# Projections of a recurrent mixer in rounds of four PSUM banks, with the low parts on VectorE

## The diff under test

The products of k and v run in rounds of four banks, with two sets of banks in turn; a half of the tokens takes two rounds over the same inputs. A round of w or a uses the fourth bank of the set that comes next. The subtraction of an input's low part moves from GpSimd to VectorE, the ring of inputs grows to 14, and a slot is taken by the order in which slots come free. VectorE turns out of PSUM, without the copy `hid`. The work of ScalarE and VectorE for taking round r stands in their streams behind the last input that can be made before round r ends. Raw weights have three tiles, and the first four tiles of k's weights are split at the end of the feed-forward.

```diff
                 load_ahead(sp, ahead, s_ahead)
+                sp.wait_ge(s_wlo, 2 * FT)
+                for k in range(2, READY):
+                    sp.dma_start(next_raw[k], next_w[k * P:(k + 1) * P, :]).then_inc(s_next, 16)
...
+                act.wait_ge(s_up, 2 * FT)
+                act.wait_ge(s_ahead, 16 * len(ahead))
+                act.wait_ge(s_next, 16 * (READY - 2))
+                for k in range(READY):
+                    act.copy(n_hi[:, k, :], next_raw[k]).then_inc(s_nexthi, 1)
                 act.wait_ge(s_alo, FT)
...
+                def split_next(k):
+                    dve.wait_ge(s_nexthi, k + 1)
+                    dve.tensor_tensor(n_lo[:, k, :], next_raw[k], f32(n_hi[:, k, :]), ALU.subtract)
+                split_next(0)
+                split_next(1)
                 inverse_by_token(dve, s_std, by_token, idn, diag, s_diag)
+                split_next(2)
+                split_next(3)
...
-    RX, RY, RS, LEAD = 12, 4, 4, 3
-    groups = [("k", 0), ("w", 0), ("k", 1), ("w", 1), ("v", 0), ("a", 0), ("v", 1), ("a", 1)]
+    RX, RY, RS, RW = 14, 4, 4, 3
+    gens = [("k", 0), ("w", 0), ("k", 1), ("w", 1), ("v", 0), ("a", 0), ("a", 1), ("v", 1)]
+    rounds = [("k", 0, 0), ("k", 0, 1), ("w", 0, None), ("k", 1, 0), ("k", 1, 1), ("w", 1, None),
+              ("v", 0, 0), ("a", 0, None), ("v", 0, 1), ("a", 1, None), ("v", 1, 0), ("v", 1, 1)]
...
+        of_gen = [[r for r, (job, hf, _part) in enumerate(rounds) if (job, hf) == gen] for gen in gens]
+        slot, freed, ends = [], [], [0] * RX
+        for g, k in steps:
+            i = min(range(RX), key=lambda q: ends[q])
+            slot.append(i)
+            freed.append(ends[i])
+            ends[i] = KT * of_gen[g][-1] + k + 1
+        split_at = {KT * gens.index(("v", 0)) + k: KT * of_gen[gens.index(("k", 1))][-1] + k + 1 for k in range(KT)}
+        def count_before(r):
+            return sum(1 for n in range(len(steps)) if max(freed[n], split_at.get(n, 0)) < KT * (r + 1))
+        takes = {}
+        for r in range(len(rounds)):
+            takes.setdefault(count_before(r) - 1, []).append(r)
+        banks, users = [], {}
+        sets = 0
+        for job, hf, part in rounds:
+            if part is None:
+                banks.append([4 * (sets % 2) + 3])
+            else:
+                banks.append([4 * (sets % 2) + i for i in range(4)])
+                sets += 1
+        left, turns, stored = {}, {}, {}
+        emitted = 0
+        for r, (job, _hf, _part) in enumerate(rounds):
+            for i in banks[r]:
+                emitted += 2 if job == "w" else 1
+                left[r, i] = emitted
+                if job in wide:
+                    stored[r, i] = len(stored)
                 if job != "v":
+                    turns[r, i] = len(turns) + 1
...
+                for n in range(READY, READY + RW):
+                    load(n)
...
+                for n in range(READY + RW, KT + RW):
+                    sp.wait_ge(s_wlo, n - RW - READY + 1)
                     load(n)
-                m = 0
-                for g, (job, hf) in enumerate(groups):
-                    if (job, hf) == ("k", 1):
-                        for n in range(KT + 2, KT + LEAD):
-                            load(n)
-                    if (job, hf) == ("v", 0):
-                        for n in range(KT + LEAD, 2 * KT):
-                            load(n)
-                    for i in banks[g] if job in wide else ():
-                        if job == "k":
-                            sp.wait_ge(s_turn, turns[g, i])
-                            dst = key[hf * HALF // CH:(hf + 1) * HALF // CH, :, i, :].rearrange("c p t -> p c t")
-                            sp.dma_start(dst, chunks(out[:, m % RS, :])).then_inc(s_st[m % RS], 16)
-                        m += 1
-                for i, t in enumerate((hw, ha)):
-                    sp.wait_ge(s_turn, turns[4 * i + 3, 7])
-                    sp.dma_start(key[:, :, KT + i, :].rearrange("c p t -> p c t"), chunks(t[:, :])).then_inc(s_hid, 16)
+                sp.wait_ge(s_llo, 1)
+                sp.dma_start(lw[:, :, :], io["a1"].rearrange("(k p) n -> p k n", p=P)).then_inc(s_lw, 16)
+                for r in range(4):
+                    store(r)
+                for n in range(KT + RW, 2 * KT):
+                    sp.wait_ge(s_wlo, n - RW - READY + 1)
+                    load(n)
+                for r in range(4, len(rounds)):
+                    store(r)
...
+                def take(r):
+                    job, hf, _part = rounds[r]
+                    act.wait_ge(s_pe, KT * (r + 1))
+                    for i in banks[r]:
                         if job in wide:
+                            m = stored[r, i]
+                            if m < KEYS + RS:
+                                after(act, s_st[m % RS], 16 * (m // RS))
                             else:
+                                act.wait_ge(s_put[m % RS], 16 * ((m - KEYS) // RS))
+                            act.copy(out[:, m % RS, :], ps[:, i, :]).then_inc(s_ev, 1)
                         else:
+                            dst = low[:, hf * HALF:(hf + 1) * HALF]
+                            if job == "w":
+                                act.activation(dst, ps[:, i, :], ACT.Tanh).then_inc(s_ev, 1)
+                                act.activation(ps[:, i, :], ps[:, i, :], ACT.Tanh).then_inc(s_ev, 1)
+                            else:
+                                act.wait_ge(s_hid, 16)
+                                act.copy(dst, ps[:, i, :]).then_inc(s_ev, 1)
...
+                uppers = 0
+                for n, (g, k) in enumerate(steps):
+                    job, hf = gens[g]
+                    j = KT * (wide.get(job, 0) - 1) + k
+                    if hf == 0 and j >= READY:
+                        act.wait_ge(s_w[j % RW], 16 * ((j - READY) // RW + 1))
+                        if job == "v":
+                            act.wait_ge(s_pe, split_at[n])
+                        act.copy(w_hi[:, k, :], raw[j % RW]).then_inc(s_whi, 1)
+                    if k == 0 and job in "wa" and hf == 0:
+                        act.wait_ge(s_lw, 16 * ("wa".index(job) + 1))
+                        if job == "a":
+                            act.wait_ge(s_pe, KT * (of_gen[gens.index(("w", 1))][-1] + 1))
+                        act.copy(l_hi[:, :, :], lw[:, :, :]).then_inc(s_lhi, 1)
+                    if n == 0:
+                        act.wait_ge(s_own, 2)
+                    if g == 0:
+                        act.wait_ge(s_hn, k + 1)
+                    after(act, s_lo, n - RY + 1)
+                    act.activation(y[:, n % RY, :], hn[:, k, hf * HALF:(hf + 1) * HALF], ACT.Copy,
+                                   scale=own[:, mix_of[job] - 1, k:k + 1]).then_inc(s_sc, 1)
+                    upto = n if n in takes else n - 1
+                    while uppers <= upto:
+                        upper(uppers)
+                        uppers += 1
+                    for r in takes.get(n, ()):
+                        take(r)
...
-                def lower(n):
-                    pool.wait_ge(s_hi, n + 1)
-                    pool.tensor_tensor(x_lo[:, n % RX, :], y[:, n % RY, :], f32(x_hi[:, n % RX, :]),
-                                       ALU.subtract).then_inc(s_lo, 1)
...
+                def lower(n):
+                    dve.wait_ge(s_hi, n + 1)
+                    dve.tensor_tensor(x_lo[:, slot[n], :], y[:, n % RY, :], f32(x_hi[:, slot[n], :]),
+                                      ALU.subtract).then_inc(s_lo, 1)
...
+                    if n < KT - 2:
+                        norm(n + 2)
+                    j = KT * (wide.get(job, 0) - 1) + k
+                    if hf == 0 and j >= READY:
+                        dve.wait_ge(s_whi, j - READY + 1)
+                        dve.tensor_tensor(w_lo[:, k, :], raw[j % RW], f32(w_hi[:, k, :]), ALU.subtract).then_inc(s_wlo, 1)
                     if k == 0 and job in "wa" and hf == 0:
+                        dve.wait_ge(s_lhi, "wa".index(job) + 1)
+                        dve.tensor_tensor(l_lo[:, :, :], lw[:, :, :], f32(l_hi[:, :, :]), ALU.subtract).then_inc(s_llo, 1)
+                    upto = n if n in takes else n - 1
+                    while lowers <= upto:
+                        lower(lowers)
+                        lowers += 1
+                    if n == 2 * KT:
 
                         dve.memset(own_rstd[:, :], 0.0).then_inc(s_pick, 1)
                         for q in range(BLOCKS):
@@ -1216,39 +1252,45 @@
                             dve.wait_ge(s_pick, q + 1)
                             dve.scalar_tensor_tensor(own_rstd[:, c_ - lo:e_ - lo], rstd[:, c_:e_], pick[:, q:q + 1],
                                                      own_rstd[:, c_ - lo:e_ - lo], ALU.mult, ALU.add).then_inc(s_pick, 1)
+                    for r in takes.get(n, ()):
+                        turn(r)
...
+                last = {}
```

(190 more changed lines are left out.)

## The program it belongs to

```python
def mix(i):
    return h + d_prev * mu[0, i] + d_next * mu[1, i]
k = f32(mix(1) @ w_rkv[1])
v = f32(mix(2) @ w_rkv[2])
xw, xa = mix(3), mix(4)
lw = einsum(tanh(einsum(xw, w1)), w2)      # rank 64, two directions
la = einsum(einsum(xa, a1), a2)
```

## Where the time went without the edit

| what | value |
|---|---|
| median of three runs | 2109.13 us |
| profiled execution, its span | 2111.36 us, 2109.6 us |
| first and last matmul of the stage that the change acts on | 955.2 and 1208.3 us |
| matmuls in it, each 128x128 by 512 | 864 |
| matmuls in 600 to 700 us, at a granted clock of 1.00 | 433 |
| matmuls in 1130 to 1210 us, at 0.91 | 277 |

### One profiled run, no edit

How to read it: one execution, slowest core, us unless ns; L and a number is a source line. 1 busy time by engine, 2 the same in 40 slices (tenths; PEclk the granted TensorE clock), 3 DMA queues, 4 the chain that set the end, 5 groups by cost and what they waited for, 6 DMA issues and landing times. The chain is left out here.

```text
span 2109.6 us, 30210 instructions; the slowest of 8 cores (2084.9 to 2109.6 us)
## 1 busy us (share of the span) xinstructions
PE 1750.6 (83%) x12797; PEld 1453.2 (69%) x12797; DVE 1054.8 (50%) x1438; ACT 653.7 (31%) x1052; POOL 511.7 (24%) x356
## 2 busy tenths in 40 slices
PE   2989999999999999978598936688888863598698
PEld 1777787788888887757476734466666753598697
DVE  6554324343443425368978522545545517743454
ACT  4323212121222212134545302334444343112243
POOL 2152322332223312102425441211111106300000
PEclk9987799999999999988798956577777875559899
DMA  5142211221022210233232080011111101112794
GB/s 180 32 123 58 60 26 34 60 61 40 21 60 60 60 40 21 61 80 102 48 86 64 35 270 31 12 30 23 24 24 24 37 11 35 45 23 73 238 301 155
DMA packets 193064, 146.05 MB, mean 69 GB/s; under 512 B 91823, under 2 KB 173871, under 8 KB 192930
## 3 DMA queue, kind: packets, MB, share of 16 engines
q1 hardware_dynamic: 187634, 126.42, 21.6%
q0 software_dynamic: 5296, 17.71, 2.6%
HBM read 124.10 MB, written 19.99 MB: 68 GB/s over the span
## 5 line engine op out<-in xcount | busy, mean ns | idle before, releaser
L108 PE MATMUL f_up<-l_x_hi,f_w_hi 128*128 128x512 f32 x704 | 284.9, 405 | 3.7 <-DVE f_t L891 3.7
L109 PE MATMUL f_up<-l_x_lo,f_w_hi 128*128 128x512 f32 x704 | 284.1, 403 | 0.0
L110 PE MATMUL f_up<-l_x_hi,f_w_lo 128*128 128x512 f32 x704 | 283.8, 403 | 0.0
L882 DVE TENSOR_TENSOR f_up<-f_up,l_rstd 128x1024 f32<-128x1024 f32 x44 | 54.1, 1230 | 291.4 <-PE f_up L110 291.4
L108 PEld LDWEIGHTS f_up<-l_x_hi,f_w_hi 128*128 128x128 f32 x704 | 136.5, 194 | 36.6 <-issue 4.5
L110 PEld LDWEIGHTS f_up<-l_x_hi,f_w_lo 128*128 128x128 f32 x704 | 136.4, 194 | 32.3
L109 PEld LDWEIGHTS f_up<-l_x_lo,f_w_hi 128*128 128x128 f32 x704 | 136.5, 194 | 32.3 <-issue 0.3
L108 PE MATMUL f_dn<-f_a_hi,f_wo_hi 128*128 128x512 f32 x352 | 140.6, 399 | 15.2 <-DVE l_h L905 8.4
L784 POOL TENSOR_TENSOR f_w_lo<-l_ff_w,f_w_hi 128x1024 fp32r<-128x1024 f32 x42 | 107.5, 2579 | 180.2 <-ACT f_w_hi L711 180.2
L719 ACT ACTIVATE f_t<-f_up,l_taps 128x1024 f32<-128x1024 f32 x44 | 53.1, 1207 | 314.7 <-DVE f_up L882 314.7
L109 PE MATMUL f_dn<-f_a_lo,f_wo_hi 128*128 128x512 f32 x352 | 139.2, 396 | 0.0
(11 more groups left out here) (550 smaller groups left out, 3719.5 us busy)
## 6 DMA issues: line engine op xcount, KB each, us to landing
l_ff_w<-ffn_in SPq DMA_DIRECT2D x44, 512.0 KB, 7.5
l_ff_w<-ffn_in SPq DMA_DIRECT2D x22, 1024.0 KB, 12.7
f_wo<-ffn_out SPq DMA_DIRECT2D x11, 1024.0 KB, 6.0
l_ff_wo<-ffn_out SPq DMA_DIRECT2D x11, 1024.0 KB, 15.1
l_mix_w<-w_rkv SPq DMA_DIRECT2D x16, 512.0 KB, 4.1
fn_x<-fnet_fold SPq DMA_DIRECT2D x8, 512.0 KB, 6.2
fn_xr<-x_feat SPq DMA_DIRECT2D x8, 512.0 KB, 4.9
scr_h<-l_h SPq DMA_DIRECT2D x8, 512.0 KB, 3.8
```

Source lines behind the costliest of these rows:

```text
L108: pe.matmul(out, whi, xhi, start=first, stop=False)
L109: pe.matmul(out, whi, xlo, start=False, stop=False)
L110: return pe.matmul(out, wlo, xhi, start=False, stop=last)
L882: dve.tensor_tensor(flat, flat, rstd[:, :], ALU.mult).then_inc(s_scl, 1)
```

## Timing with the edit

The kernel now needs 0.67% more time.

The kernel after takes 2124.11 us in the median of 20 runs, against 2109.86 us for the kernel before in as many. The ratio is 1.0067 (95% interval 1.005 to 1.0084): 0.7% slower, about 14 us. Some executions of every kernel run at a lower clock on one or both dies and take longer by some per cent: medians are over all runs, ratios over the others alone. The profiled execution took 2120.29 us; the span of its slowest core is 2118.6 us.

The account below looks back on a forecast made before the run. TensorE, waiting for late-turned banks, was to bound the stage: 200 us of work plus 71 of stops, first round, later start and slow clock, 271 against 253; emptying 3 us later made 21 more, 2130 us, range 2098 to 2152.

Parts of the forecast that it names:

- The places of the stops: TensorE waits for the small rounds' banks: 20 us in k's second half, 21, 7 and 4 ahead of v's first three rounds.
- VectorE relieved by work taken on: VectorE's second addition per input, slowed from 0.75 to 1.85 us by GpSimd's subtraction, loses that slowing when the subtraction moves.
- The size: Whole kernel: 21 us more than before, from a stage of about 271 us against 253 and later emptying of its last banks.
- The two shorter stops: TensorE's waits before v's second and third rounds: 7 and 4 us.
- The first round: Start of the stage: the first round runs at the pace of VectorE's inputs, costing 8 us.
- The last banks: End of the stage: its last four banks empty 3 us later.
- 200 of work: The stage's 864 matmuls at the feed-forward's pace, 433 in 100 us: 200 us of TensorE work.
- 8 for slow clock after the stops: TensorE runs at slow clock after each stop in the stage, 8 us together.
- The later start: Start of the stage: it begins 3 us later.
- The other side: VectorE and ScalarE reach the bank turns in time, four stops of 52 us vanish: 2079 us; faster by over 1%: 0.15.

## Review

### Why the prediction was right

The kernel after was forecast to be slower, at 2130 us between 2098 and 2152, and took 2124.1.

**Main cause.** The change lets small rounds (w and a, one PSUM bank each) use the fourth bank of the set that the next wide round needs, but puts the emptying and turning of that bank behind the last input that VectorE can make in the meantime. TensorE takes its work in order: it runs the first nine matmuls of the round, in three banks, and then stands in front of the fourth until VectorE has made up to eight more inputs that the waiting matmul does not need. The trace after shows four such stops, 20.5, 19.2, 4.2 and 2.3 us, 46.2 together. With the small rounds emptied and turned earlier in the streams of ScalarE and VectorE, and nothing else changed, the stops were 4.0 us and the kernel 0.9856 of the time of before, where the change as it stands is 1.0067. The place of that emptying and turn costs about 45 us, more than the rest of the change brings (about 30).

The Trainium skill, in "PSUM — Partial Sum Buffer", section "Engine vs sequencer instructions", says that matmuls start and complete in program order; the trace agrees, as the nine matmuls of round four (k, second half) in three free banks are followed by 20.55 us of idle time, though the input of the tenth was the same as that of the nine.

**The places of the stops, right.** The prediction counted in which place of VectorE's stream each bank is turned and when TensorE wants it, and got 20, 21, 7 and 4 us. Measured: 20.5, 19.2, 4.2, 2.3. It needed only the pace of an input, 2.05 us, from single durations in the trace before; in the trace after VectorE's inputs there follow each other at 2.05 us. The 0.6 us that it estimated for a subtraction is less than the 0.69 measured, but instructions overlap a little, and from start to start a subtraction takes 0.6 (1016.79 to 1017.39).

**VectorE relieved by work taken on, right.** The prediction held that the subtraction on GpSimd slows VectorE's second addition from 0.75 to 1.85 us. After the move the addition takes 0.752 us in the median, and VectorE's busy time in the stage fell from 198.5 to 164.0 us although it does 64 subtractions of 0.69 us more. With that one part alone put into the kernel before, VectorE was busy 166.8 us and the kernel took 0.995 of its time; with the subtraction put back on GpSimd in the kernel after, the ratio was 1.0211 in place of 1.0067. The Trainium skill, in "SBUF — State Buffer", section "Who interferes with whom", says that a VectorE instruction with two SBUF inputs contends with a GpSimd instruction that reads SBUF. The trace of the kernel after with the subtraction back on GpSimd agrees: the addition from 1039.05 takes 1.84 us in place of 0.75 while GpSimd's subtraction runs from 1039.08 for 1.26 us, and the addition from 1024.89, with no subtraction beside it, takes 0.75.

**The size, too large by half.** The forecast was 21 us, measured were about 14. Three terms were too big. The two shorter stops: 11 us were expected, 6.5 measured. The first round: 8 us of waiting were expected because VectorE makes its inputs more slowly than TensorE uses them, and 2.3 were found after the first matmul. The last banks: 3 us were expected for emptying them at the end, but TensorE's wait between this stage's last matmul and the next stage's first is 32.6 us after and 32.9 before, so nothing of it shows. Against them stand two that were too small: TensorE's busy time, slow clock included, is 212.8 us where 200 of work and 8 for slow clock after the stops had been put down, and 3.0 us of waiting for low parts in the first round of a had not been seen. The 8 were about right: with the small rounds turned earlier, and so hardly a stop, busy time is 205.2 us, 7.6 less. It is the 200, taken at a pace without any slow clock, that was too low. The later start was as reckoned, 3 us: the first matmul waits 10.1 us in place of 7.6. So the total is nearer than its terms, since some were too big and some too small.

**The other side, named but not reached.** The prediction said that the kernel would take 2079 us if VectorE and ScalarE reached the turns in time. With the turn moved ahead it took 2070.9 where the kernel before took 2101.7: 30.8 us less than before, where 30 had been reckoned. That the two are so close is in part chance: the sum behind 2079 kept the 8 us of slow clock, most of which went with the stops, and the 200 us of work were 5 too few.

### What to carry to other kernels

When several engines run fixed streams, write down for each buffer that is used again where its release stands in the releasing engine's stream, and when the user wants it; the work that stands ahead of a release, and that the user does not need yet, sets how long the stop can be. "Make all that can be made, then empty" cost nothing here for the banks of the wide rounds, which are wanted later (no wait for them is left), and 46.2 us for the bank that is wanted next. A small piece of work that shares a bank with a large one should be emptied as soon as it is done.

### What the runs showed of the hardware that was not expected

Moving work onto the busier engine made that engine less busy: with its own 64 subtractions, 44 us, VectorE was busy 164.0 us in the stage where it had been busy 198.5, since its second additions take 0.75 us again, where the median was 1.85 beside GpSimd's subtractions. With that move alone in the kernel before it was 166.8 us. A change of function on ScalarE also lies in the path of the small round's turn: in the kernel after, the load of a function table ahead of the tanh took 1.28 us of the 2.5 us between the end of ScalarE's last cast, at 1029.83, and VectorE's turn at 1032.33. ScalarE's timeline, kernel after:

```profile
1029.21 0.62 ACT L1122 CAST mp_x_hi<-mp_y 128x512 fp32r<-128x512 f32 x1 [1.43 <-DVE mp_y L1231]
1029.85 1.28 ACT L1138 ACT_TABLE_LOAD   x1
1031.14 0.60 ACT L1138 ACTIVATE mp_low<-mp_ps 128x512 f32<-128x512 f32 x1
1031.63 0.59 ACT L1139 ACTIVATE mp_ps<-mp_ps 128x512 f32<-128x512 f32 x1
```
